# Two transformer blocks on one core: stage ends by token halves, down products output by output

**Profiler page.** The page is one execution under the profiler, slowest core; times in us unless marked ns, Lnnn a source line. Parts: engine busy times, 40 slices in busy tenths (PEclk is TensorE's granted clock), DMA queues, the critical chain, the costliest instruction groups (busy, mean ns, idle before and its releaser), DMA issues.

```text
span 3069.4 us, 33375 instructions
## 1 busy us (share of the span) xinstructions
PE 2944.0 (96%) x13720; PEld 2381.5 (78%) x13720; DVE 1127.0 (37%) x2052; ACT 1064.5 (35%) x1429; POOL 1237.9 (40%) x932
## 2 busy tenths in 40 slices
PE   7999998999999999999999989999989999899998
PEld 6888876766887888877888778888868877778886
DVE  7344026964224311014220166666641141232201
ACT  3222134344344322223222345445432253432221
POOL 2454433232225344443444423434424435444442
PEclk9999999899999999999999999999999999999999
DMA  6454222111112122221222212212212322222221
GB/s 254 190 210 187 95 83 78 56 55 63 55 55 96 69 96 96 96 96 69 96 96 96 96 66 80 72 69 83 69 55 96 110 81 98 83 79 99 97 96 69
DMA packets 41848, 290.77 MB, mean 95 GB/s; under 512 B 4576, under 2 KB 6880, under 8 KB 9568
## 3 DMA queue, kind: packets, MB, share of 16 engines
q1 hardware_dynamic: 36320, 257.17, 23.4%
q10 hardware_dynamic: 5376, 31.46, 2.6%
HBM read 286.52 MB, written 2.10 MB: 94 GB/s over the span
## 4 chain that ended last, share of the span: by engine, by line
PE 89%; DVE 5%; ACT 3%; issue 1%; DMA 1%; POOL 1%; SPq 0%; DVEq 0%; ACTq 0%
PE PS L208 25%; PE PS L210 25%; PE PS L209 25%; PE PS L1864 2%; PE PS L629 1%; PE PS L1651 1%; PE PS L2445 1%; POOL WLO L194 1%; PE PS L1880 1%; PE PS L573 1%; PE PS L1120 1%; PE PS L401 1%; PE PS L1417 1%; PE PS L1623 1%; ACT WHI L181 1%
## 5 line engine op out<-in xcount | busy, mean ns | idle before, releaser
L194 POOL TENSOR_TENSOR WLO<-RAW,WHI 128x512 fp32r<-128x512 f32 x928 | 1237.7, 1365 | 1794.0 <-ACT WHI L181 1794.0
L208 PE MATMUL PS<-AHI,WHI 128*128 128x512 f32 (+1 forms) x2472 | 976.3, 395 | 29.1 <-DVE ALO L362 11.5
L210 PE MATMUL PS<-AHI,WLO 128*128 128x512 f32 (+1 forms) x2472 | 949.5, 384 | 0.0
L209 PE MATMUL PS<-ALO,WHI 128*128 128x512 f32 (+1 forms) x2472 | 949.2, 384 | 0.0
L181 ACT ACTIVATE WHI<-RAW 128x2048 fp32r<-128x2048 f32 x232 | 443.7, 1913 | 502.8 <-DMA RAW<-in_weights 481.5
L208 PEld LDWEIGHTS PS<-AHI,WHI 128*128 128x128 f32 x2472 | 469.4, 190 | 140.7 <-issue 32.5
L209 PEld LDWEIGHTS PS<-ALO,WHI 128*128 128x128 f32 x2472 | 469.7, 190 | 92.4 <-issue 6.7
L210 PEld LDWEIGHTS PS<-AHI,WLO 128*128 128x128 f32 x2472 | 468.8, 190 | 93.1
L208 PE MATMUL PS<-HHI,WHI 128*128 128x512 f32 x704 | 274.5, 390 | 0.3 <-DVE MOD L637 0.3
L210 PE MATMUL PS<-HHI,WLO 128*128 128x512 f32 x704 | 274.6, 390 | 0.0
L209 PE MATMUL PS<-HLO,WHI 128*128 128x512 f32 x704 | 274.6, 390 | 0.0
(11 more groups left out here) (416 smaller groups left out, 3449.0 us busy)
## 6 DMA issues: line engine op xcount, KB each, us to landing
RAW<-in_weights SPq DMA_DIRECT2D x232, 1024.0 KB, 4.8
MW<-in_w_mod ACTq DMA_DIRECT2D x10, 2560.0 KB, 9.8
MWF<-in_w_mod SPq DMA_DIRECT2D x8, 1024.0 KB, 15.3
MW<-in_w_mod SPq DMA_DIRECT2D x1, 2560.0 KB, 27.9
X<-in_xT SPq DMA_DIRECT2D x1, 2048.0 KB, 14.0
out_xT<-X ACTq DMA_DIRECT2D x8, 256.0 KB, 2.0
MEMT<-in_memT ACTq DMA_DIRECT2D x1, 1024.0 KB, 5.1
MASKB<-in_consts ACTq DMA_DIRECT2D x1, 576.0 KB, 3.7
```

What stands on the lines that cost most here:

```text
L194: m = pool.tensor_tensor(WLO[:, n % SLOTS, cols], RAW[:, n % SLOTS, cols], WHI[:, n % SLOTS, cols].bitcast(F32), ALU.subtract)
L208: pe.matmul(out, WHI[:, slot, cols], hi, start=first, stop=False)
L209: pe.matmul(out, WHI[:, slot, cols], lo, start=False, stop=False)
L210: return pe.matmul(out, WLO[:, slot, cols], hi, start=False, stop=last)
```

**Timings so far.**

- median of 3 runs: 3066.3 us (3065.56 to 3073.03)
- the profiled execution's own time: 3070.84 us
- its span: 3069.4 us
- TensorE matmul busy: 2944.0 us, 96%
- VectorE, ScalarE, GpSimd busy: 37%, 35%, 40%
- granted TensorE clock, mean: 0.979
- chain that ended last: TensorE 89%, VectorE 5%, ScalarE 3%

**Computes.**

```python
x = x + 0.5 * gt1 * rms_norm(swiglu(h, w_gate1, w_up1, w_down1), g_post_ffn1)   # end 1
u = rms_norm(x, g_pre_mix) * (1 + sc2) + sh2
x = x + gt2 * rms_norm(hybrid_mixer(u, ...), g_post_mix)                         # end 2
h = rms_norm(x, g_pre_ffn2) * (1 + sc3) + sh3
x = x + 0.5 * gt3 * rms_norm(swiglu(h, ...), g_post_ffn2)                        # end 3
# second block
h = rmsnorm(x, ffn1_pre_g)
x = x + 0.5 * rmsnorm(swiglu_2(h, ...), ffn1_post_g)                             # end 4
h = rmsnorm(x, mix_pre_g)
x = x + rmsnorm(y @ w_out, mix_post_g)                                           # end 5
h = rmsnorm(x, mem_pre_g)
x = x + rmsnorm(mem_cross_attention(h, rmsnorm(mem, mem_kv_g), ...), mem_post_g) # end 6
h = rmsnorm(x, ffn2_pre_g)
x = x + 0.5 * rmsnorm(swiglu_2(h, ...), ffn2_post_g)                             # end 7
```

**Change tried.** All ends use one routine. Most outputs of a stage are made at full width; the last ones (one output of an FFN, four of a square product) are made for the first 256 tokens and then for the last 256. While the second half is made, the first half's squares are summed and its norm starts. The next stage takes the first half, and the sums of the second half are put between its products. The deferred roots go: the second norm is always applied to X. In an FFN each output of the down product is finished over all 22 blocks before the next, its weights are stored in that order, and the weight feeds of ScalarE stand behind finished outputs. The memory stage makes its first queries by halves with a value product between. The result is stored by halves, from SyncE.

```diff
+FFN_OUTPUTS = [6, 4, 7, 0, 1, 2, 3, 5]
+SQUARE_PAIRS, MO_PAIRS = (2, 0, 1, 3), (0, 2, 1, 3)
...
+    SUM = 4
+    class End:
...
+        def y_sum(self, h):
+            r, cols, last = self.r, halves_of[h], DB - 1
+            pe.wait_ge(*(y_ln(r, 0) if h else y_copy(r, self.order.index(SUM))))
+            pe.wait_ge(*y_ssq(r, *self.key(last - 1, h)))
+            pe.matmul(PS[:, SUM, cols], ONES[:, :], SSQ[:, cols], start=True, stop=False)
+            pe.wait_ge(*y_sq(r, last, h))
+            pe.matmul(PS[:, SUM, cols], ONES[:, :], self.SQ[:, last % 2, cols], start=False, stop=True) \
+                .then_inc(*y_sum.up(r, h))
+        def x_sum(self, h, *blocks):
...
+    def finish_stage(end, feeds, gain, s=None, mul=None, shift=None):
...
+            for _ in range(feeds[0]):
+                feed()
+            for j in range(DB):
+                take_y(j)
+                for _ in range(feeds[1].get(j, 0)):
                     feed()
+            root(0, y_sum(r, 0), y_ln, rin_y, r)
+            rest = list(late)
+            if s is None:
+                for j in rest:
+                    take_y(j, 1)
+                root(1, y_sum(r, 1), y_ln, rin_y, r)
                 return
+            few = len(rest) == 1
+            if not few:
+                take_y(rest.pop(0), 1)
             for d in range(DB):
+                square_x(d, 0)
+                if d == 3 and not few:
+                    take_y(rest.pop(0), 1)
+            if few:
+                feed()
             root(0, sq_sum(s, DB - 1, 0), rms_ln, rin_x, s)
+            if not few:
+                feed()
+                take_y(rest.pop(0), 1)
             for d in range(DB):
                 high(d, 0)
+                if d == (1 if few else 3):
+                    take_y(rest.pop(0), 1)
+                if d == 5:
+                    root(1, y_sum(r, 1), y_ln, rin_y, r)
+            for d in range(DB):
+                square_x(d, 1)
+            feed()
             root(1, sq_sum(s, DB - 1, 1), rms_ln, rin_x, s)
             for d in range(DB):
                 high(d, 1)
...
+            residual(0)
...
+                dve.wait_ge(*rin_x(s, 0))
+                scale(0, 0)
+                for d in range(DB):
+                    if d + 1 < DB:
+                        scale(d + 1, 0)
+                    if d and rest:
+                        add_square(rest.pop(0), 1)
+                    low(d, 0)
+            residual(1)
+            if s is not None:
+                dve.wait_ge(*rin_x(s, 1))
...
 by_halves:
+                    if h == 0 and c == 0 and q == 2:
+                        end.y_sum(1)
+                    if h == 0 and c == 1:
+                        end.x_sum(1, *{0: (0,), 1: (1,), 2: (2,), 3: (3, 4), 4: (5, 6, 7)}.get(q, ()))
...
 ffn, down product:
+            for j, d in enumerate(end.order[:-1]):
...
+                for q in range(FB):
+                    if at % 16 == 0:
+                        n, slot = take()
+                    if j == 0 and q % 2 == 0:
+                        pe.wait_ge(*h_lo(k, q // 2, 1))
+                    m = three(PS[:, d], slot, slice(at % 16 * P, (at % 16 + 1) * P), (HHI[:, q], HLO[:, q]),
+                              q == 0, q == FB - 1)
...
+            for h, cols in enumerate(halves_of):
...
+                    if h and q == 3:
+                        end.y_sum(0)
+                    if h:
+                        end.x_sum(0, *{10: (0,), 11: (1,), 12: (2,), 13: (3,), 14: (4,), 16: (5, 6, 7)}.get(q, ()))
...
-            for t in range(NI - 2 if before else NI - 1):
-                feed()
...
+        finish_stage(end, (1, {0: 2, 1: 1, 2: 2, 3: 1, 4: 1, 5: 2}), gain, **next_stage)
...
 square_linear:
+        for h, cols in enumerate(halves_of):
+            for c, (n, slot) in zip(pairs[2:], chunks):
...
+                        if h and q % 2:
+                            if step == 1:
+                                end.y_sum(0)
+                            end.x_sum(0, *{5: (0,), 6: (1,), 7: (2, 3), 8: (4, 5), 9: (6, 7)}.get(step, ()))
+                            step += 1
...
 memory:
-            q(0)
+            k_product(0)
+            n, slot = take()
+            q_half(0, slot)
+            v(0)
+            q_half(1, slot)
...
-    for d in range(DB):
-        act.wait_ge(*x_new(6, d))
-        act.dma_start(io["out"][d * P:(d + 1) * P, :], X[:, d]).then_inc(s_out, 16)
+    for h, cols in enumerate(halves_of):
+        for d in range(DB):
+            sp.wait_ge(*x_new(6, d, h))
+            sp.dma_start(io["out"][d * P:(d + 1) * P, cols], X[:, d, cols]).then_inc(s_out, 16)
...
-        for c in range(FB // 2):
-            chunk(blocks(down[c * 256:(c + 1) * 256]))
+        rows = [down[q * P:(q + 1) * P, d * P:(d + 1) * P] for d in FFN_OUTPUTS for q in range(FB)]
+        for c in range(0, len(rows), CH // P):
+            chunk(*rows[c:c + CH // P])
```

More of the change, by code:

```diff
@@ L223, in build, with sum_squares, first_norm @@
     y_mm = signal("y_mm")
[L225 to L236, removed]
-            for d in range(DB):
-                sum_squares(s, d)
+    HALF = S // 2
+    halves_of = [slice(0, HALF), slice(HALF, S)]
+    SQ0 = sb("SQ0", [P, 2, S], F32, R + 88)
+    def sum_squares(d):
+        pe.wait_ge(*sq(0, d))
+        pe.matmul(PS[:, 0], ONES[:, :], SQ0[:, d % 2], start=d == 0, stop=d == DB - 1).then_inc(*sq_sum.up(0, d))
+    def first_norm(mul, shift):
+        T = sb("T0", [P, 3, S], F32, R + 92)
         def on_act():
@@ new lines, in build, with __init__, key, place @@
+    class End:
+        def __init__(self, r, full, split, copied, copied_halves, SQ):
+            self.r, self.full, self.order, self.SQ = r, full, full + split, SQ
+            self.copied, self.copied_halves, self.moved = copied, copied_halves, {}
+            self.YF = sb(f"YF{r}", [P, len(copied), S], F32, R + 95)
+            self.YH = [sb(f"YH{r}_{h}", [P, len(c), HALF], F32, R + 95 + 2 * len(copied) + h * len(copied_halves[0])) if c else None
+                       for h, c in enumerate(copied_halves)]
+            self.s = self.SQX = None
+        def key(self, j, h):
+            return (j,) if j < len(self.full) else (j, h)
+        def place(self, j, h):
+            d = self.order[j]
+            return PS[:, d] if j < len(self.full) else PS[:, self.moved.get((d, h), d), halves_of[h]]
+        def copy_of(self, j, h):
+            d = self.order[j]
+            if j < len(self.full):
+                return self.YF[:, self.copied.index(d)] if d in self.copied else None
+            return self.YH[h][:, self.copied_halves[h].index(d)] if d in self.copied_halves[h] else None
+        def y_sum(self, h):
[7 more added lines that the diff above has]
+        def x_sum(self, h, *blocks):
+            if self.s is None:
+                return
+            for d in blocks:
+                if d == 0:
+                    pe.wait_ge(*y_ln(self.r, h))
+                pe.wait_ge(*sq(self.s, d, h))
+                pe.matmul(PS[:, SUM, halves_of[h]], ONES[:, :], self.SQX[:, d % 4], start=d == 0, stop=d == DB - 1) \
+                    .then_inc(*sq_sum.up(self.s, d, h))
@@ L300, in on_act, with take_y @@
+    def finish_stage(end, feeds, gain, s=None, mul=None, shift=None):
+        r, order, SQ, n_full = end.r, end.order, end.SQ, len(end.full)
+        TR = sb(f"TR{r}", [P, 2, HALF], F32, R + 111)
+        late = list(range(n_full, DB))
+        if s is not None:
+            T, SQX = sb(f"T{s}", [P, 3, HALF], F32, R + 92), sb(f"SQX{r}", [P, 4, HALF], F32, R + 107)
+            end.s, end.SQX = s, SQX
         def on_act():
-            for j, d in enumerate(order):
-                act.wait_ge(*y_mm(r, d))
+            def take_y(j, h=0):
+                d, k = order[j], end.key(j, h)
+                cols = slice(0, S) if j < n_full else halves_of[h]
+                act.wait_ge(*(y_mm(r, d) if j < n_full else y_mm(r, d, h)))
@@ L313, in on_act @@
[L313 to L317, removed]
+                    act.wait_ge(*y_ssq(r, *end.key(j - 2, h)))
+                act.activation(SQ[:, j % 2, cols], end.place(j, h), ACT.Square).then_inc(*y_sq.up(r, *k))
+                if end.copy_of(j, h) is not None:
+                    act.activation(end.copy_of(j, h), end.place(j, h), ACT.Copy).then_inc(*y_copy.up(r, *k))
@@ new lines, in root, with square_x @@
+            def root(h, sums, ln, rin, key):
+                cols = halves_of[h]
+                act.wait_ge(*sums)
+                act.activation(RIN[:, cols], PS[:, SUM, cols], ACT.Ln, bias=EPSC[:, 0:1], scale=1.0 / D) \
+                    .then_inc(*ln.up(key, h))
+                act.wait_ge(*ln(key, h))
+                act.activation(RIN[:, cols], RIN[:, cols], ACT.Exp, scale=-0.5).then_inc(*rin.up(key, h))
+            def square_x(d, h):
+                act.wait_ge(*x_new(r, d, h))
+                if d >= 4:
+                    act.wait_ge(*sq_sum(s, d - 4, h))
```

(175 more changed lines are left out.)

351 lines of the change are left out of this document (104 added, 247 removed).

**Estimate beforehand.** TensorE was taken as the limit on either side of seven stage ends, with VectorE's norm chain ending the gaps between. Gains per end from starting it earlier summed to about 26 us, giving 3040 us, range 3018 to 3062.

**Outcome.** New time over old: 1.007, so slower.

The changed kernel takes 3091.18 us (median of 4 runs, 3087.55 to 3092.65) against 3068.41 us for the kernel before: 22.8 us longer, ratio 1.007 with an interval of 1.0058 to 1.0081. Its profiled span is 3086.2 us. TensorE's matmuls are busy for 2955.6 us (2944.0 before), the mean granted clock is 0.976 (0.979).

A forecast was written before the change was run, and what follows sets the result against it.

The forecast's parts named there:

- ends 1 and 2: First two of seven stage ends: gain of 3 to 4 us at the first and 7 at the second.
- end 3: Third stage end, which had deferred the norm's factor: gain of only 2 us, because its deferred start is lost.
- end 4: Fourth stage end: gain of 3 to 4 us, as at the first.
- ends 5 and 6: Nothing at the fifth stage end, where a key product already fills the gap; 6 us gained at the sixth.
- end 7: Last stage end: only the second half's VectorE work remains behind TensorE, which saves 4 us.
- the chain of VectorE limits the ends, and it starts earlier: Stage ends: VectorE's residual and norm end TensorE's gaps; start about 6.5 us earlier at FFN ends, 11 at square ends.
- the change does not shorten this: VectorE at stage ends: 16 operations of about 0.48 us per half, some 15 us per half, 30 for both, unchanged.
- the size of the feeds: Weight feeds on ScalarE between the norm's roots: one can hold the chain up by 1 to 2 us.
- down products that outrun their weight chunks: Four FFNs: feeds wait for finished outputs, 6 us lost per output in a few places, 3085 us; slower 0.09.

**Why the prediction was wrong.**

**The main cause.** The forecast was 3040 us, 26 us or so faster; the kernel takes 3091.18 us, 22.8 us slower than before. Two weight feeds per stage end were put into the norm chain. Each starts a GpSimd pass of 5.5 us over the fed chunk, and under it VectorE's operations on the new activations take 1.5 us instead of 0.47. With these twelve passes cut to sixteen columns a piece the kernel took 3029.55 us, 61.6 us less. With the full passes kept and TensorE merely released earlier it took 3081.07 us: the 51.5 us between those two runs are what the passes cost, and at most some 10 us were chunks that came late (the kernel before itself moves by 3 us between the sets of runs). With five of the twelve passes moved behind the chain, and nothing left out, it took 3066.44 us. The loss is not all waiting: of the 58.4 us between the profiled spans with full and with cut passes, 34.6 are TensorE standing still and 23.8 are its busy time on as many products (14576), at a mean clock of 0.976 against 0.985 of 2.4 GHz. The forecast had no term for that.

**Where it was lost.** Between the same products in the profiles of the three kernels (the first of each FFN's down product, the first on tile E of the second mixer), us against the kernel before:

| stretch | forecast | changed kernel | its passes cut short |
|---|---|---|---|
| ends 1 and 2 | 10 to 11 faster | 3.8 slower | 14.3 faster |
| end 3 | 2 faster | 0.5 faster | 8.5 faster |
| end 4 | 3 to 4 faster | 4.3 slower | 5.5 faster |
| ends 5 and 6 | 6 faster | 15.7 slower | 9.4 faster |
| end 7 | 4 faster | 4.1 faster | 4.1 faster |

End 7 has no feed in its chain, and there the change does what was forecast. At the other ends, with two passes each, the last two columns lie 8 to 13 us an end apart, and most of what the change lost against the kernel before lies around ends 5 and 6, where also two chunks came late, for waits of 4.5 and 2.7 us.

**Right: the chain of VectorE limits the ends, and it starts earlier.** At the first end it starts at 432.31 us instead of 445.76, 13 us earlier where 6.5 were forecast, and TensorE's gap shrinks from 18.1 to 4.1 us. With the passes cut short (the low part of the twelve chunks left out, as many products made) the kernel is 37 us faster than before (3029.55 against 3066.37 in the same set of runs), more than the forecast 26 us and inside the forecast range of 3018 to 3062. So the mechanism was there, and was more than eaten up. That this lands near the sum is in part luck: 12.2 us of it are a shorter busy time of TensorE (2931.8 against 2944.0), which the sum did not contain, and GpSimd had less work than in the change itself.

**Right: the last end.** Forecast was a saving of 4 us; the time from the last product to the end of the span went from 16.9 to 11.0 us, and from the first down product to the end it is 4.1 us shorter.

**Wrong: "the change does not shorten this", some 15 us for each half.** The size was near by a wrong count: 16 operations of 0.48 us are 7.7 us, but a half has 32 of them (16 for the residual, 16 for the norm), and both halves with their roots took 27.4 us at the first end. What failed is that this would hold after the change. The durations were those of the kernel before, 0.48 us, taken in stretches in which GpSimd was idle: its passes there began at 439.07 and 479.41 us, and the chain ran from 445.76 to 473.13. After the change the chain at the first end takes 41.4 us instead of 27.4; without the long passes it takes 33.7. The same operation has two durations, and which one holds depends on what else was moved into the stretch. The view of tile RIN that gave the 0.48 us had the sign in another line, the scaling of the very first norm:

```profile
L266 DVE SCALAR_TENSOR_TENSOR T<-X,COEF,RIN x8: 747/748/1769, 42.1 to 52.1; 128x512 f32<-128x512 f32 x8
```

Its maximum is more than twice its median; the slow one started at 52.09 us, under a GpSimd pass that began at 50.32.

**Wrong: the size of the feeds, "1 to 2 us" on ScalarE.** The feed was seen as the 1.9 us that ScalarE needs ahead of a root. That part is nothing: with it cut out as well, the kernel took 3028.11 us instead of 3029.55. The term that was left out is what the feed sets off on GpSimd, 4 to 5 us each, twelve times, where the forecast had 1 to 2 us at an end.

**Wrong rival: down products that outrun their weight chunks.** Its time, 3085 us, was near, its mechanism was not. All of TensorE's waits for low parts come to 14.2 us (9.7 and 4.5) against 10.5 us before, and the one wait of 4.5 us stands in the memory stage; ahead of the down products TensorE waited for no low part at all.

**What is left of the strict order.** Putting the second half's residual between the first half's scalings again gives 3078.18 us with the passes in place, but with passes and feeds cut short 3059.84 us instead of 3028.11. So the order of the halves is no cost by itself. That it gives 13 us back while the passes are full was not taken apart.

**What to carry to other kernels.**

When a transfer or a weight conversion is moved, follow it to the last engine that it sets in motion, and look at what runs beside that engine in the new place; the cost can lie on a third engine. A duration read from a quiet stretch is a lower bound once other engines' work is moved into it: look at the maximum beside the median. Here moving one `feed()` behind the chain was worth 24.7 us, as much as the forecast of the whole rewrite.

**What the runs showed of the hardware.**

A VectorE operation with two inputs in SBUF waits while GpSimd works through its own: a piece of GpSimd takes 1.37 us (mean 1366 ns for 128x512), and a VectorE operation of 0.47 us that meets it takes 1.48. At the first end the first four operations on T and ALO take 5.02 us under a pass of four such pieces (442.08 to 447.10) and 1.94 us when the pass is short (446.17 to 448.11): 3 us lost per pass. GpSimd loses much less: the pass takes 5.50 us there and 5.03 us at 410.25 in the same kernel, when VectorE is idle. ScalarE's high parts between them keep their 0.51 us.

The Trainium skill's page "SBUF — State Buffer", section "SBUF: two separate sides", says that a VectorE operation with two SBUF inputs and a GpSimd operation that reads SBUF share a port pair, and that the one that comes second is held for the whole instruction of the first. The rows agree on VectorE's side: 1.48 us is about a piece of 1.37 us and a rest.

Not every VectorE operation is held, and one with a single SBUF input can be. Two lines of the kernel before:

```profile
L849 DVE TENSOR_TENSOR PRD<-PS,SIL x88: 677/692/693, 69.3 to 2933.2; 128x512 f32<-128x512 f32 x88
...
481.82 1.40 DVE L1241 TENSOR_SCALAR REST<-REST 128x512 f32<-128x512 f32 x1
```

The product that reads one input from PSUM never takes more than 0.69 us, though at least 36 of the 88 ran under a GpSimd pass. The operation on REST, one input and in SBUF, takes 1.40 us under the pass that began at 479.41 us and 0.43 us at 488.73, when GpSimd is idle.

The mean share of 2.4 GHz granted to TensorE is 0.976 in the changed kernel, 0.979 before, and 0.985 with the passes cut short, where its waits for the low parts of activations fall from 35.8 to 7.7 us: part of the 61.6 us is clock that came back with the waits. The changed kernel at end 1 shows it:

```profile
446.40 0.41 PE L212 MATMUL PS<-AHI,WLO 128*128 128x256 f32 x1
446.61 0.41 PE L210 MATMUL PS<-AHI,WHI 128*128 128x256 f32 x1
...
452.12 0.28 PE L212 MATMUL PS<-AHI,WLO 128*128 128x256 f32 x1
452.24 0.28 PE L210 MATMUL PS<-AHI,WHI 128*128 128x256 f32 x1
```

TensorE had stood still for 3.77 us ahead of 445.84; from 445.80 to 450.30 us the granted clock is 0.50 (1.2 GHz) and half-width products follow each other every 0.21 us, from 451.50 to 455.30 it is 1.00 (2.4 GHz) and they follow every 0.12. With the passes cut short it is 1.00 from 440 to 470 us.
